# A mixture-of-experts kernel: slot-tile transposes placed between matmuls, slot tiles on the Pool queue, weight loads reordered

### What is the reference?

```python
def grouped_moe(h, router_w, router_bias, w_gate, w_up, w_down):
    B_, L, D = h.shape                     # D = 1024
    t = h.reshape(B_ * L, D)
    aff = jax.nn.sigmoid((t @ router_w).astype(jnp.float32))
    ...                                    # best group of 4 experts, top 2 in it
    gates = jnp.sum(jax.nn.one_hot(idx, N_EXPERTS, dtype=jnp.float32) * w[..., None], axis=1)
    out = jnp.zeros((t.shape[0], D), jnp.float32)
    for e in range(N_EXPERTS):
        he = jax.nn.silu(t @ w_gate[e]) * (t @ w_up[e])     # D_EXPERT = 256
        out = out + gates[:, e:e + 1] * (he @ w_down[e])
    return out.astype(h.dtype).reshape(B_, L, D)

for l in range(DEPTH):
    ...
    h_l = modulate(rmsnorm(x, norm2_w[l]), sh2, sc2)
    x = x + g2 * grouped_moe(h_l, router_w, router_bias, moe_w_gate[l], moe_w_up[l], moe_w_down[l])
```

### What was edited?

The slot tiles are loaded by plain transfers on Pool's queue, in the order 0, 1, 3, 2 of each group, and the loads on SyncE's and ScalarE's queues are gone. The eight transposes of a tile are split into two halves that stand after the third and the sixth step of `up` of another item; tiles 0 of the next group are turned in the last `up` of this one. The two halves of a group's first tile stand around `turn` and ahead of `down` of the preceding group. The second pair's gate/up weights of its second expert, and its down weights, wait until the layer's first slot tile has landed. At the border of the layers SyncE no longer waits for the last `down` before it issues layer 1's first three projection weights; the small loads stand behind those.

```diff
@@ -500,19 +500,6 @@
                 for e in range(2):
                     sp.dma_start(dn[j][e], dram["moe_w_down"][l, 2 * q + e].rearrange("(p f) n -> p f n", f=2)).then_inc(s_dn[j], 16)
 
-            def load_slots(l, g):
-
-                gg = N_GROUPS * l + g
-                for v in (2, 0, 1, 3):
-                    at = gg + 1 if v == 0 else gg
-                    if v == 0 and g + 1 == N_GROUPS:
-                        continue
-                    sp.wait_ge(s_turned_ps[v], 2 * at)
-                    if at:
-                        sp.wait_ge(s_slot[v], 16 * at)
-                    r0 = (2 * (at - N_GROUPS * l) + v // 2) * 2 * P + v % 2 * P
-                    sp.dma_start(slot_tok[:, v, :], slots[r0:r0 + P, :]).then_inc(s_slot[v], 16)
-
             def load_experts(l):
 
 
@@ -523,14 +510,11 @@
                 load_gu(l, 1, 0)
                 sp.wait_ge(s_oT_ps, 2 * before(l + 1, NQ))
                 sp.wait_ge(s_mod, mod_at[(l + 1, 0, 4, 0)] if l + 1 < DEPTH else len(mods))
+                sp.wait_ge(s_x1, 2 * before(l + 1, NQ))
+                sp.wait_ge(s_slot[0], 16 * (N_GROUPS * l + 1))
                 load_gu(l, 1, 1)
-                sp.wait_ge(s_x1, 2 * before(l + 1, NQ))
                 load_dn(l, 1)
-                sp.wait_ge(s_scattered, 32 * before(l + 1, NQ))
-                load_slots(l, 0)
                 for q in range(2, PAIRS):
-                    if q % 2 == 0:
-                        load_slots(l, q // 2)
                     load_gu(l, q, 0)
                     load_gu(l, q, 1)
                     load_dn(l, q)
@@ -575,11 +559,6 @@
                 sp.dma_start(w_uq[0:96, :, :], dram["mla_w_uq"][l].rearrange("(k p) n -> p k n", p=96)).then_inc(s_uq, 16)
 
             for l in range(DEPTH):
-                if l:
-                    sp.wait_ge(s_convT, 2 * l)
-                    sp.wait_ge(s_dn_used, PAIRS * l)
-                    load_small(l)
-                    load_uq(l)
                 for n in range(layer_ends[l - 1] if l else 0, layer_ends[l]):
                     load_unit(n)
                     if n == 1:
@@ -614,6 +593,10 @@
                         sp.wait_ge(s_filled, 16 * (SLOTS // P))
                         load_uq(0)
                     if l and units[n] == ("in", l, V_U):
+                        sp.wait_ge(s_convT, 2 * l)
+                        sp.wait_ge(s_dn_used, PAIRS * l)
+                        load_small(l)
+                        load_uq(l)
                         sp.wait_ge(s_x2, before(l, NQ))
                         load_decays(l)
                     if units[n] == ("ada", l, 1, 3):
@@ -1043,24 +1026,22 @@
                         ins.then_inc({"gu0": s_gu_used[0], "gu1": s_gu_used[1], "dn": s_dn_used}[which], waiting[which])
                         waiting[which] = 0
 
-                def turn_slots(g, v, prev):
-
+                def turn_half(g, v, r, prev):
 
                     gg = N_GROUPS * l + g
-                    pe.wait_ge(s_slot[v], 16 * (gg + 1))
+                    if r == 0:
+                        pe.wait_ge(s_slot[v], 16 * (gg + 1))
+                    if prev is not None:
+                        pe.wait_ge(s_turned[prev[0]], prev[1])
                     h = slot_tok[:, v, :].rearrange("q (p k) -> q k p", k=KD)
-                    for r in range(2):
-                        if prev is not None:
-                            pe.wait_ge(s_turned[prev[0]], prev[1])
-                        for j in range(4):
-                            last = T.transpose(ps[:, 3, tok(j)], h[:, 4 * r + j, :], ident[:, :])
-                            if j == 0:
-                                release("gu1", last)
-                        last.then_inc(s_turned_ps[v], 1)
-                        prev = (v, 2 * gg + r + 1)
-                    return prev
-
-                def up(g, items, k):
+                    for j in range(4):
+                        last = T.transpose(ps[:, 3, tok(j)], h[:, 4 * r + j, :], ident[:, :])
+                        if j == 0:
+                            release("gu1", last)
+                    last.then_inc(s_turned_ps[v], 1)
+                    return v, 2 * gg + r + 1
+
+                def up(g, items, k, ahead=None):
                     q, c = items[k]
                     gg = N_GROUPS * l + g
                     i = PER * gg + k
@@ -1090,9 +1071,13 @@
                                     release("gu0", last)
                                 elif kk == 4 and leaves:
                                     last.then_inc(s_gu_used[0], 1)
+                        if ahead and kk in (2, 5):
+                            tile, prev = ahead
+                            ahead = tile, turn_half(*tile, kk // 3, prev)
                     last.then_inc(s_up_ps, 1)
                     if leaves:
                         waiting["gu1"] += 1
+                    return ahead[1] if ahead else None
 
                 def turn(g, items, k):
                     gg = N_GROUPS * l + g
@@ -1132,13 +1117,10 @@
                     if k == 3 or (k == 1 and items is WHOLE) or (k == 0 and items is SHORT):
                         waiting["dn"] += 1
 
-                def finish(g):
-                    turn(g, WHOLE, 3)
-                    down(g, WHOLE, 3)
-
                 def body(g, items):
                     gg = N_GROUPS * l + g
                     order = list(items)
+                    following = (g + 1, 0) if g < N_GROUPS - 1 else None
                     if items is SHORT:
 
                         waiting["gu0"] += 1
@@ -1146,19 +1128,18 @@
 
                         for v in (1, 3):
                             pe.sem_inc(s_turned_ps[v], 2)
-                        prev = turn_slots(g, 2, (0, 2 * gg + 2))
+                        tiles = [(g, 2), following]
                     else:
-                        prev = turn_slots(g, 1, (0, 2 * gg + 2))
-                        prev = turn_slots(g, 2, prev)
+                        tiles = [(g, 1), (g, 3), (g, 2), following]
+                    prev = turn_half(*tiles[0], 0, (0, 2 * gg + 2))
                     if g:
-                        finish(g - 1)
+                        turn(g - 1, WHOLE, 3)
+                    prev = turn_half(*tiles[0], 1, prev)
+                    if g:
+                        down(g - 1, WHOLE, 3)
                     for p in range(1, len(order)):
-                        up(g, items, order[p])
-                        if p == 1:
-                            if items is WHOLE:
-                                prev = turn_slots(g, 3, prev)
-                            if g < N_GROUPS - 1:
-                                turn_slots(g + 1, 0, prev)
+                        ahead = (tiles[p], prev) if tiles[p] else None
+                        prev = up(g, items, order[p], ahead)
                         turn(g, items, order[p - 1])
                         if p >= 2:
                             down(g, items, order[p - 2])
@@ -1173,7 +1154,7 @@
 
                 pe.wait_ge(s_mod, mod_at[(l + 1, 0, 4, 0)] if l + 1 < DEPTH else len(mods))
                 pe.wait_ge(s_flags, l + 1)
-                turn_slots(0, 0, (3, 2 * N_GROUPS * l) if l else None)
+                turn_half(0, 0, 1, turn_half(0, 0, 0, (2, 2 * N_GROUPS * l) if l else None))
                 for g in range(N_GROUPS):
                     up(g, WHOLE, 0)
                     second = pe.value_load(flags[0:1, g:g + 1], min_val=0, max_val=1)
@@ -1183,7 +1164,8 @@
                     waiting.update(carried)
                     with pe.Else():
                         body(g, SHORT)
-                finish(N_GROUPS - 1)
+                turn(N_GROUPS - 1, WHOLE, 3)
+                down(N_GROUPS - 1, WHOLE, 3)
                 pe.drain().then_inc(s_dn_used, waiting["dn"])
                 waiting["dn"] = 0
                 over = pe.value_load(flags[0:1, 4:5], min_val=0, max_val=1)
@@ -1528,12 +1510,6 @@
                         rows_out(g, items, 2)
 
 
-                act.wait_ge(s_scattered, 32 * before(l + 1, NQ))
-                gg = N_GROUPS * l
-                if l:
-                    act.wait_ge(s_turned_ps[0], 2 * gg)
-                    act.wait_ge(s_slot[0], 16 * gg)
-                act.dma_start(slot_tok[:, 0, :], slots[0:P, :]).then_inc(s_slot[0], 16)
                 act.wait_ge(s_flags, l + 1)
                 for g in range(N_GROUPS):
                     silu(g, WHOLE, 0)
@@ -2008,9 +1984,9 @@
 
             def experts(l):
 
-                def slot_copy(g, v):
+                def slot_copy(g, v, halves=range(2)):
                     gg = N_GROUPS * l + g
-                    for r in range(2):
+                    for r in halves:
                         dve.wait_ge(s_turned_ps[v], 2 * gg + r + 1)
                         V.tensor_copy(slot_hT[:, v, 4 * r:4 * r + 4, :],
                                       ps[:, 3, :].rearrange("p (k n) -> p k n", k=4)).then_inc(s_turned[v], 1)
```

(26 more changed lines are left out.)

### Where does the old version spend its time?

One profiled execution on the slowest core, in us unless ns is written; L12 is line 12 of the kernel. 1 busy time (PEld: TensorE's weight loads), 2 busy tenths in 40 slices (PEclk: granted clock), 3 DMA queues, 4 the chain that ended last, 5 costly groups with the idle time before them and its releaser, 6 DMA issues. The chain is left out here.

```text
span 1224.2 us, 10679 instructions
## 1 busy us (share of the span) xinstructions
PE 949.7 (78%) x4044; PEld 479.9 (39%) x4044; DVE 371.7 (30%) x714; ACT 205.4 (17%) x422; POOL 118.6 (10%) x174
## 2 busy tenths in 40 slices
PE   4799998879998965989869509998788728974681
PEld 1455555355533532333323107665454513331220
DVE  1400295266622251111011062056362321110013
ACT  0210202352211100010100132122520100000001
POOL 1400100022200020000000142011030010000002
PEclk8899997898999976989889858997998757987896
DMA  8812596003825565568793563352063561589873
GB/s 317 312 69 72 185 405 241 1 1 134 297 86 207 176 256 219 207 242 308 280 403 143 184 227 112 106 176 98 1 228 134 188 257 69 211 342 386 346 279 138
DMA packets 84705, 246.19 MB, mean 201 GB/s; under 512 B 6768, under 2 KB 17648, under 8 KB 80288
## 3 DMA queue, kind: packets, MB, share of 16 engines
q1 hardware_dynamic: 77008, 218.94, 47.9%
q10 hardware_dynamic: 4176, 13.77, 3.1%
q0 software_dynamic: 3456, 12.58, 2.7%
HBM read 213.30 MB, written 31.98 MB: 200 GB/s over the span
## 5 line engine op out<-in xcount | busy, mean ns | idle before, releaser
L1081 PE MATMUL ps<-wring,hT_buf 128*64 128x512 f32 x384 | 189.3, 651 | 1.6 <-issue 1.1
L720 PE MATMUL ps<-wring,hT_buf 128*128 128x384 f32 (+3 forms) x576 | 178.7, 471 | 0.0
L720 PEld LDWEIGHTS ps<-wring,hT_buf 128*128 128x128 f32 x576 | 108.4, 194 | 68.9 <-issue 8.4
L1081 PE MATMUL ps<-dec_buf,hT_buf 128*64 128x512 f32 x192 | 100.1, 682 | 29.1 <-DMA wring<-in_moe_w_up 27.6
L1056 PE MATMUL ps<-ident,tokens 128*128 128x128 f32 x192 | 39.7, 339 | 72.7 <-DMA tokens<-slots 32.8
L1081 PE MATMUL ps<-mla_buf,hT_buf 128*64 128x512 f32 x192 | 89.3, 621 | 0.0
L2015 DVE COPY hT_buf<-ps 128x512 f32<-128x512 f32 x48 | 33.2, 692 | 157.6 <-PE ps L1056 155.1
L1081 PEld LDWEIGHTS ps<-wring,hT_buf 128*64 128x64 f32 x384 | 56.1, 150 | 57.9 <-issue 56.9
L660 PE MATMUL ps<-wring,c_pad 128*32 128x512 f32 x384 | 51.3, 658 | 23.5 <-DMA wring<-in_ada_w 23.5
L1081 PEld LDWEIGHTS ps<-dec_buf,hT_buf 128*64 128x64 f32 x192 | 29.5, 158 | 95.2 <-issue 92.8
L1056 PEld LDWEIGHTS ps<-ident,tokens 128*128 128x128 f32 x192 | 27.7, 200 | 94.3 <-issue 63.5
(11 more groups left out here) (213 smaller groups left out, 1173.8 us busy)
## 6 DMA issues: line engine op xcount, KB each, us to landing
wring<-in_ada_w SPq DMA_DIRECT2D x24, 2048.0 KB, 8.6
wring<-in_moe_w_gate SPq DMA_DIRECT2D x32, 512.0 KB, 12.3
wring<-in_moe_w_up SPq DMA_DIRECT2D x32, 512.0 KB, 14.3
wring<-in_moe_w_down SPq DMA_DIRECT2D x16, 1024.0 KB, 11.1
tail_buf<-in_moe_w_down SPq DMA_DIRECT2D x16, 1024.0 KB, 8.1
tokens<-slots SPq DMA_DIRECT2D x30, 512.0 KB, 5.8
wring<-in_w_in SPq DMA_DIRECT2D x8, 1536.0 KB, 12.7
slots<-work ACTq DMA_DIRECT2D x24, 512.0 KB, 6.8
```

The source lines that it names most:

```text
L720: last = T.matmul(ps[:, 4 + j % 2, cols], hT[:, k, tok(t)], w[:, k, cols], start=(k == 0), stop=(k == KD - 1))
L1081: last = T.matmul(ps[half, i % 2, :].rearrange("p (u n) -> p u n", u=2), slot_hT[:, v, kk, half], gu[m % 2][e][:, :, kk, :], start=(kk == ...
```

### How fast was the old version?

| | before |
|---|---|
| median of 3 runs | 1225.63 us (1224.85 to 1229.13) |
| profiled execution, its own time | 1226.07 us |
| its span in the trace | 1224.2 us |
| PE busy | 949.7 us (78%) |
| DVE, ACT, POOL busy | 371.7, 205.4, 118.6 us |
| granted TensorE clock, mean | 0.867 |
| moved by DMA | 246.19 MB, mean 201 GB/s |
| `up` matmuls (L1081), three groups | 189.3 + 100.1 + 89.3 us |
| slot-tile transposes (L1056) | 39.7 us busy, 72.7 us idle ahead of them |

### What happened to the run time?

The edit saved 5.0% of the run time.

The changed kernel takes 1167.81 us (median of 4, 1162.99 to 1175.1), the kernel before 1227.38 us in its 4 executions. The ratio is 0.9504, 95% interval 0.9467 to 0.9541: about 61 us, or 5.0%, off. The profiled execution is the slowest of the four (1175.1 us), with a span of 1173.3 us against 1224.2.

The account below looks back on a forecast made before the run. In the expert stages TensorE and the transfers were taken to hold each other up. Gains of 10 + 8 + 4 + 5 + 6 + 8 + 12 = 53 us off 1225.6 gave 1173 us, range 1148 to 1200 us.

Parts of the forecast that it names:

- Transposes: Expert stages: fewer TensorE waits for VectorE's copies out of one bank, 10 us off layer 0, about 8 off layer 1.
- the clock: Expert stages of both layers: denser TensorE work keeps the clock up, 4 us off over both.
- Weights behind slot tiles: SyncE's queue, layer 1: later pairs' weights stood behind slot tiles waiting for transposes; only the late issue comes back, 12 us.
- Starts: Start of each layer's expert stage: second pair's weights put behind first slot tile (layer 0, 5 us) and scatter (layer 1, 6 us).
- Border of the layers: Between layers: layer 1's projection weights meet the gather; they now leave while the last items compute, 8 us off.
- The slower side: Halves inside `up` stop TensorE, clock falls, second pair's weights arrive late: 1245 us; chance of over 0.5% slower 0.04.

### Why was the prediction right, and which terms were off?

The forecast was 1173 us with a range of 1148 to 1200; the kernel took 1167.81 us. It added seven gains to 53 us; the stages that the change touches gave 56.5 us. That the sum was so close is partly luck: the transposes were put too low in layer 0 and too high in layer 1, and the starts too low.

**The main cause** is TensorE's shorter expert stages: 209.8 to 191.0 us for the items of layer 0, 174.5 to 158.7 for those of layer 1, together 34.6 of the 56.5 us. Two edits bring them: slot-tile loads on Pool's queue, so that weight loads no longer stand behind them, and transposes placed between matmuls, so that TensorE no longer waits for VectorE's copies. The table has the four combinations; the first is the kernel before, and the other three also hold the second pair's weights back and have the new border:

| items of layer 0 / layer 1, us | tiles on SyncE's queue | tiles on Pool's queue |
|---|---|---|
| transposes in clusters | 209.8 / 174.5 | 209.6 / 162.4 |
| transposes between matmuls | 215.4 / 176.4 | 191.0 / 158.7 |

In layer 0 either edit alone gains nothing and both together gain 18.8 us. In layer 1 the free queue alone gains 12.1 us and the interleaving 3.7 more; the interleaving alone gains nothing there either. With tiles on SyncE's queue the loads stood in one order only, that of the kernel before.

**Transposes: the term that was too small in layer 0, too large in layer 1.** The forecast took 10 us for waits on VectorE's copies in layer 0, 8 in layer 1 and 4 for the clock over both. With only the transposes put back into clusters, layer 0 took 18.6 us more and layer 1 3.7 us more. Layer 0's 18.6 us are, to 0.1 us, 12.3 us of copy waits, 8.0 us of busy time and 2.4 us of waits around `down`, less 4.2 us more that the changed kernel waited for weights. Two errors stand behind the term in layer 0. The copy waits of layer 0 are 18.1 us over the whole stage; the forecast read 11.9 from a window that began 20 us late. And the clock was under-priced: in layer 0 alone it rose from 0.89 to 0.95 and the same 768 matmuls took 7.0 us less. The Trainium skill, "TensorE: Matmul & The Clock Gate", section "A second HAM failure mode: psum-queue depth-cycling", describes a bf16 kernel whose short idles between groups of matmuls made the clock swing between its two levels (1.2 and 2.4 GHz) and cost throughput. The trace of this float32 kernel agrees. In the items of layer 0 the clock was 0.89 with the transposes in clusters (18 copy waits) and 0.95 with them between matmuls (4). In one stretch of 30 us at the same place TensorE was busy 23.91 us at 0.83 with clusters, falling to 0.50 in them, and 30.00 us at 1.00 without. For layer 1 the forecast argued by likeness with layer 0. But layer 1 is held by its weights: three loads on its chain of waits take 52.0 us at 382 to 414 GB/s. The interleaving took 6.8 us off the copy waits there (11.5 to 4.7), and the waits for weights grew by 7.1 (9.7 to 16.8), with the clock at 0.89 either way.

**Weights behind slot tiles: right for the queue's move by itself.** The forecast took 12 us for layer 1, from weights issued late behind slot tiles, and nothing for layer 0. With tiles on Pool's queue and the transposes left in clusters, layer 1 gained 12.1 us (its waits for weights fell from 21.6 to 9.7) and layer 0 0.2 us. What it did not see is that the interleaving depends on this move: with the tiles back on SyncE's queue and the transposes interleaved, TensorE waited 28.8 and 31.1 us for weights, and 39 of the 61 us were lost. The Trainium skill, "DMA: Bandwidth & Descriptors", section "Issuing engines are not separate DMA queues", says that transfers issued by several engines share the same 16 DMA engines and that spreading them saves only the time to start them. The bandwidth half agrees: both queues together moved 401, 414 and 382 GB/s during layer 1's three weight loads, about the 412 GB/s of a full window of the kernel before. The saving half does not hold here as it stands: a start took about 0.4 us, but with the tiles on SyncE's queue the weights of one group stood behind tile loads that waited 13.9 and 12.0 us for transposes.

**Starts: right in kind, 5 forecast and 5.9 measured in layer 0, 6 and 10.1 in layer 1.** The forecast held that the second pair's weights, issued early, slowed the first slot tile in layer 0 and the scatter in layer 1. Only the scatter's share was counted in layer 1. The first tile came behind it against the same traffic: from the last scatter's issue to the landed tile 18.3 us before and 8.1 after. With the second pair's weights early again the kernel lost 14.1 us in the two starts, and 14 us by the ratios of the whole times.

**Border of the layers: right, 8 forecast, 5.9 measured.** The forecast held that layer 1's projection weights slowed the gather of the experts' outputs. With the early issue of these weights alone undone the border took 43.5 us, its old length (43.6). The gather, not VectorE's combining, carried the difference: VectorE was busy 20.2 to 20.4 us in it either way.

**The slower side did not come.** The forecast's way to a slower kernel (1245 us) was that the half transposes inside `up` would stop TensorE for each copy, and that the second pair's weights would come late. Between the two halves in an `up` stand 12 of its 32 recorded matmuls, 2.73 us on the chain of waits, which cover a copy of 0.69 us, and the copy waits fell from 18.1 to 5.8 us in layer 0. The second pair's weights were not late: in the first 50 us of either layer's items TensorE waited for no weights. Waits for those of later pairs grew a little in layer 0, to 9.0 us from 6.0.

### What carries over to other kernels?

- Before work is moved to a later place on one engine, follow the buffer that this work releases: a queue that waits for that buffer in program order may hold loads that have nothing to do with it. Here moving transposes paid 18.6 us in layer 0 with the tile loads on a queue of their own, and cost 5.6 us with them on the weights' queue.
- Short waits of TensorE for a copy can cost more than their length, since the clock can fall with them: in layer 0, 12.3 us fewer copy waits came with 8.0 us less busy time for the same matmuls. Put such work between matmuls that do not depend on it. It pays where TensorE is the limit (layer 0) and hardly where the weights are (layer 1).
- A load that is needed later should not leave beside a short transfer that the chain needs now: holding 4 MB back by one semaphore brought 14 us, early issue of the next stage's weights 6 us at the border.

### What was not expected of the hardware?

The scatter of 2 MB in layer 1 held the first tile back for 3.51 us after its last issue when it ran alone and for 10.46 us beside 4 MB of weights. Its four transfers, in order of issue, took from issue to landing, with the second pair's weights held back and with them issued early:

| us | first | second | third | fourth |
|---|---|---|---|---|
| weights held back | 3.6 | 3.5 | 3.8 | 4.1 |
| weights early | 3.6 | 5.6 | 9.7 | 11.0 |

The first, issued 2.3 us before the first weight load (959.05 against 961.38 us), was not slowed. The second was, although its issue began 0.8 us before that load's (960.55 us). So a start a little ahead of bulk traffic did not keep a transfer clear of it. The reason inside the DMA engines was not tested apart.
